# Key and value projections of the memory tokens as seven block products each, with the weight sums formed in place on GpSimd

## The diff under test

The memory is cut into 2x2 quarters, each weight matrix too, and each projection is formed by seven products P1 to P7 of quarter matrices (Strassen's scheme in the variant with shared sums) where eight were done. A key product is 16 matmuls of 128x128, a value product 4 matmuls of 128x512. GpSimd forms the sums of the memory quarters (three in free memory, one in place) and the sums of the weight quarters in place in the ring slots. ScalarE and VectorE write, add and subtract the products into K and V; GpSimd does some of these additions as well. The products take other places in the unit list than the blocks did: five value products instead of two blocks stand ahead of the mixer's output, `vP7` and `vP4` behind the cross scores. `used_up` for the value weights now follows `vP4`, and the first load of an expert's weights waits for `vP6` too, since its buffer holds the memory sums.

```diff
--- before.py
+++ after.py
...
     u += [("LT0", "A"), ("LT1", "A"), ("dqk2", "A"), ("dqk3", "A"), ("dv0", "A"), ("dv1", "A")] + [(f"memT{i}", "A") for i in range(4)]
-    u += [("M32", "A"), ("X32", "D"), ("km0", "A"), ("M64", "A"), ("sc0_0", "D"), ("sc0_1", "D"), ("X64", "D")]
-    u += [("km1", "A"), ("sc1_0", "D"), ("sc1_1", "D"), ("aT0", "A")]
+    u += [("M32", "A"), ("kP1", "A"), ("X32", "D"), ("kP2", "D"), ("M64", "A"), ("sc0_0", "D"), ("sc0_1", "D"), ("X64", "D")]
+    u += [("kP3", "A"), ("kP5", "A"), ("sc1_0", "D"), ("sc1_1", "D"), ("aT0", "A")]
     u += [("U0", "A"), ("U1", "A"), ("WT", "A"), ("sc2_0", "D"), ("sc2_1", "D"), ("S", "A"), ("O0", "A"), ("aT1", "A")]
-    u += [("WS", "D"), ("sc3_0", "D"), ("sc3_1", "D"), ("km2", "A"), ("aT2", "A"), ("O1", "A")]
-    u += [("km3", "A"), ("aT3", "A"), ("vm0", "A"), ("OD0", "A"), ("OD1", "A"), ("vm1", "A")]
+    u += [("WS", "D"), ("sc3_0", "D"), ("sc3_1", "D"), ("kP7", "D"), ("kP6", "D"), ("aT2", "A"), ("O1", "A"), ("vP1", "A")]
+    u += [("kP4", "D"), ("aT3", "A"), ("vP3", "A"), ("vP5", "A"), ("OD0", "A"), ("OD1", "A"), ("vP2", "D"), ("vP6", "D")]
     u += [("mixT0", "A"), ("mixT1", "D"), ("mixT2", "A"), ("mixT3", "D")]
...
     u += [("xq0", "A"), ("xq1", "A"), ("xs0", "D"), ("xq2", "A"), ("xs1", "D"), ("xq3", "A"), ("xs2", "D")]
-    u += [("xs3", "D"), ("vm2", "A"), ("bT", "A"), ("pT0", "A"), ("pT1", "A"), ("vm3", "A"), ("pT2", "A"), ("oT0", "A")]
+    u += [("xs3", "D"), ("vP7", "D"), ("bT", "A"), ("pT0", "A"), ("vP4", "D"), ("pT1", "A"), ("pT2", "A"), ("oT0", "A")]
     u += [("oT1", "A"), ("pT3", "A"), ("oT2", "A"), ("oT3", "A"), ("rw", "D")]
...
+        def quarter(mem3d, m, n, width):
+            return mem3d[:, 4 * m:4 * m + 4, n * width:(n + 1) * width]
+        memA = [[quarter(memT, k, m, P) for k in range(2)] for m in range(2)]
+        memS1, memS2, memS4 = (conv_out[:, 512 * i:512 * (i + 1)].rearrange("p (k t) -> p k t", k=4) for i in range(3))
+        memS3 = memA[1][0]
+        wkB = [[slots[(7 + k) % SLOTS][:, :, n * HALF:(n + 1) * HALF] for n in range(2)] for k in range(2)]
+        wvB = [[slots[(11 + k) % SLOTS][:, :, n * HALF:(n + 1) * HALF] for n in range(2)] for k in range(2)]
+        kC = [[quarter(km3, n, m, P) for n in range(2)] for m in range(2)]
+        vC = [[vm3[:, m, n * HALF:(n + 1) * HALF] for n in range(2)] for m in range(2)]
...
         mix_ready = sem("mix_ready")
+        mem_sums, wk_sums, wv_sums = sem("mem_sums"), sem("wk_sums"), sem("wv_sums")
+        km_added, vm_added, vm_copied = sem("km_added"), sem("vm_added"), sem("vm_copied")
         ln_ready = sem("ln_ready")
...
             sp.wait_ge(mix_ready, 4)
+            sp.wait_ge(unit_filled, UNIT_AT["vP6"] + 1)
             load_role(G0, 1, odd=True)
...
+            def combine_4(out, a, b, op, done):
+                for k in range(4):
+                    last = pool.tensor_tensor(out[:, k, :], a[:, k, :], b[:, k, :], op)
+                last.then_inc(done, 1)
+            pool.wait_ge(x_init, 1)
+            pool.wait_ge(act_emptied, emptied("memT3")[1])
+            pool.tensor_tensor(memS1, memA[1][0], memA[1][1], ALU.add).then_inc(mem_sums, 1)
+            pool.drain()
+            pool.tensor_tensor(memS2, memS1, memA[0][0], ALU.subtract).then_inc(mem_sums, 1)
+            pool.drain()
+            pool.tensor_tensor(memS4, memA[0][1], memS2, ALU.subtract).then_inc(mem_sums, 1)
+            pool.tensor_tensor(memS3, memA[0][0], memA[1][0], ALU.subtract).then_inc(mem_sums, 1)
+            pool.wait_ge(unit_filled, UNIT_AT["kP1"] + 1)
+            combine_4(wkB[0][0], wkB[0][1], wkB[0][0], ALU.subtract, wk_sums)
+            pool.drain()
+            combine_4(wkB[0][1], wkB[1][1], wkB[0][1], ALU.subtract, wk_sums)
+            pool.wait_ge(unit_filled, UNIT_AT["kP3"] + 1)
+            combine_4(wkB[1][1], wkB[1][1], wkB[0][0], ALU.subtract, wk_sums)
+            pool.drain()
+            combine_4(wkB[1][0], wkB[1][1], wkB[1][0], ALU.subtract, wk_sums)
+            pool.wait_ge(act_emptied, emptied("kP5")[1])
+            pool.tensor_tensor(kC[0][1], kC[0][1], kC[1][1], ALU.add)
+            pool.drain()
+            pool.tensor_tensor(kC[0][1], kC[0][1], kC[1][0], ALU.add).then_inc(km_added, 1)
+            pool.wait_ge(dve_emptied, emptied("kP6")[1])
+            pool.tensor_tensor(kC[1][1], kC[1][1], kC[1][0], ALU.add).then_inc(km_added, 1)
+            pool.wait_ge(unit_filled, UNIT_AT["vP1"] + 1)
+            combine_4(wvB[0][0], wvB[0][1], wvB[0][0], ALU.subtract, wv_sums)
...
-            for i in range(4):
-                root(i, rs16[:, 4 * i:4 * i + 4])
+            root(0, rs16[:, 0:4])
+            root(1, rs16[:, 4:8])
+            pool.drain()
+            combine_4(wvB[0][1], wvB[1][1], wvB[0][1], ALU.subtract, wv_sums)
+            pool.wait_ge(unit_filled, UNIT_AT["vP3"] + 1)
+            combine_4(wvB[1][1], wvB[1][1], wvB[0][0], ALU.subtract, wv_sums)
+            root(2, rs16[:, 8:12])
+            root(3, rs16[:, 12:16])
             pool.memset(y_sb, 0.0).then_inc(y_zero, 1)
             pool.memset(gpad, 0.0).then_inc(y_zero, 1)
+            pool.wait_ge(mix_ready, 4)
+            pool.wait_ge(act_emptied, emptied("vP5")[1])
+            combine_4(wvB[0][0], wvB[1][1], wvB[1][0], ALU.subtract, wv_sums)
+            pool.tensor_tensor(vC[0][1], vC[0][1], vC[1][1], ALU.add)
+            pool.wait_ge(dve_emptied, emptied("vP6")[1])
+            pool.drain()
+            pool.tensor_tensor(vC[0][1], vC[0][1], vC[1][0], ALU.add)
+            pool.tensor_tensor(vC[1][1], vC[1][1], vC[1][0], ALU.add).then_inc(vm_added, 1)
             root(4, rstd)
...
-            def empty_km(i):
-                empty(f"km{i}", km3[:, 2 * i:2 * i + 2, :], as3(2))
-            def empty_vm(i):
-                empty(f"vm{i}", vm3[:, i // 2, (i % 2) * HALF:(i % 2 + 1) * HALF])
...
             last.then_inc(act_emptied, 1)
-            empty_km(0)
+            empty("kP1", kC[1][0], as3(4))
             empty("M64", M1[64:128, :, 0:64], lambda ps: ps[64:128, :].rearrange("p (g s) -> p g s", g=PAIRS))
...
             diff_exp(0, 1)
-            empty_km(1)
+            empty("kP3", kC[0][1], as3(4))
+            empty("kP5", kC[1][1], as3(4))
             empty_aT(0)
...
             diff_exp(2, 1)
-            empty_km(2)
             empty_aT(2)
...
             diff_exp(3, 1)
-            empty_km(3)
+            empty("vP1", vC[0][0])
             empty_aT(3)
+            act.wait_ge(unit_filled, UNIT_AT["aT3"] + 1)
+            act.wait_ge(act_emptied, emptied("vP1")[1])
+            act.activation(vC[1][0], vC[0][0], ACT.Copy).then_inc(vm_copied, 1)
             load_gains("ln1")
-            empty_vm(0)
+            empty("vP3", vC[0][1])
+            empty("vP5", vC[1][1])
             empty_head_out("OD0", od_sb[:, 0:512], 2, 0, 512)
             empty_head_out("OD1", od_sb[:, 512:1024], 3, 1, 512)
-            empty_vm(1)
...
             act.dma_start(ranks, d["consts"][0:N_EXPERTS, K_RANK:K_END]).then_inc(ld_rank, 16)
-            empty_vm(2)
             empty("bT", ebias)
...
             empty_pT(1)
-            empty_vm(3)
             empty_pT(2)
...
-            def km_part(ps, i, j):
-                w, c = through(7, 8), 2 * i + j
-                for k in range(KC):
-                    last = pe.matmul(ps[:, j * SEQ:(j + 1) * SEQ], w(k)[:, c * P:(c + 1) * P], memT[:, k, :],
-                                     start=(k == 0), stop=(k == KC - 1))
-                return last
-            def km_unit(i):
-                channel_major(f"km{i}", through(7, 8), (2 * i, 2 * i + 1), memT)
-            def vm_unit(i):
-                token_major(f"vm{i}", memT, i // 2, through(11, 12), (i % 2) * HALF)
+            def key_product(name, a, b):
+                ps = begin(name)
+                for c in range(4):
+                    for k in range(4):
+                        last = pe.matmul(ps[:, c * P:(c + 1) * P], b[:, k, c * P:(c + 1) * P], a[:, k, :],
+                                         start=(k == 0), stop=(k == 3))
+                last.then_inc(unit_filled, 1)
+            def value_product(name, a, b):
+                ps = begin(name)
+                for k in range(4):
+                    last = pe.matmul(ps[:, :], a[:, k, :], b[:, k, :], start=(k == 0), stop=(k == 3))
+                last.then_inc(unit_filled, 1)
...
             arrived(8)
-            bank_km0 = begin("km0")
-            km_part(bank_km0, 0, 0)
+            key_product("kP1", memA[0][0], wkB[0][0])
...
             last.then_inc(unit_filled, 1)
-            km_part(bank_km0, 0, 1).then_inc(unit_filled, 1)
+            key_product("kP2", memA[0][1], wkB[1][0])
...
             last.then_inc(unit_filled, 1)
-            km_unit(1)
+            pe.wait_ge(mem_sums, 3)
+            key_product("kP3", memS4, wkB[1][1])
+            pe.wait_ge(wk_sums, 1)
+            key_product("kP5", memS1, wkB[0][0])
             scores(1)
...
             scores(3)
```

(53 more changed lines are left out.)

## The computation

```python
def mem_cross_attention(x, mem, wq, wk, wv, wo):
    B_, S_, D = x.shape
    M = mem.shape[1]
    q = (x @ wq).reshape(B_, S_, XA_HEADS, XA_DH)
    k = (mem @ wk).reshape(B_, M, XA_HEADS, XA_DH)
    v = (mem @ wv).reshape(B_, M, XA_HEADS, XA_DH)
    s = jnp.einsum('bshd,bmhd->bhsm', q, k).astype(jnp.float32) * (XA_DH ** -0.5)
    p = jax.nn.softmax(s, axis=-1)
    o = jnp.einsum('bhsm,bmhd->bshd', p.astype(v.dtype), v).reshape(B_, S_, D)
    return o @ wo

x = layer_norm(DEEPNORM_ALPHA * x + hybrid_mixer(x, ...), ln1_g[l], ln1_b[l])
x = layer_norm(DEEPNORM_ALPHA * x + mem_cross_attention(x, mem, ...), ln2_g[l], ln2_b[l])
x = layer_norm(DEEPNORM_ALPHA * x + moe_ffn(x, ...), ln3_g[l], ln3_b[l])   # top 4 of 32 experts
```

## Baseline

| what | value |
|---|---|
| median of the runs | 1212.0 us |
| the profiled execution, its span | 1213.8 us |
| TensorE matmul busy | 1058.9 us (87%) |
| TensorE weight load busy | 488.7 us (40%) |
| VectorE, ScalarE, GpSimd busy | 315.2, 187.9, 24.3 us |
| read from memory | 445.00 MB, 367 GB/s over the span |
| chain that ended last | TensorE 50%, DMA of the experts' down weights 41% |
| DMA rate, slices of 30.3 us | 139, 71, 173, 9, 209, 339, 328, 302 GB/s from 91 to 334 us, then 425 to 440 to near the end |

### Profiler output for the unedited kernel

How to read it: one execution, slowest core, us unless ns; L and a number is a source line. 1 busy time by engine, 2 the same in 40 slices (tenths; PEclk the granted TensorE clock), 3 DMA queues, 4 the chain that set the end, 5 groups by cost and what they waited for, 6 DMA issues and landing times.

```text
span 1213.8 us, 19629 instructions
## 1 busy us (share of the span) xinstructions
PE 1058.9 (87%) x7607; PEld 488.7 (40%) x7608; DVE 315.2 (26%) x993; ACT 187.9 (15%) x434; POOL 24.3 (2%) x34
## 2 busy tenths in 40 slices
PE   9999999999879889989797979796969696978786
PEld 7776874964423333323232323232323232323232
DVE  1757433212412212222121212122112121212122
ACT  0221431120111111111010101111101010101012
POOL 0110010100000000000000000000000000000000
PEclk9999999999889999999898989898989898989898
DMA  9743240587799999999999999999999999999996
GB/s 349 278 165 139 71 173 9 209 339 328 302 430 431 427 432 430 433 431 433 431 432 432 432 431 432 432 427 437 424 438 431 431 432 431 431 430 431 431 425 281
DMA packets 34953, 446.40 MB, mean 368 GB/s; under 512 B 5920, under 2 KB 6384, under 8 KB 19184
## 3 DMA queue, kind: packets, MB, share of 16 engines
q1 hardware_dynamic: 31040, 442.30, 86.3%
q10 hardware_dynamic: 3888, 3.76, 0.9%
HBM read 445.00 MB, written 1.05 MB: 367 GB/s over the span
## 4 chain that ended last, share of the span: by engine, by line
PE 50%; DMA 41%; DVE 4%; issue 2%; DVEq 1%; ACTq 1%; ACT 1%; POOLq 0%; SPq 0%; POOL 0%; PEldq 0%
DMA main<-in_exp_w_down_dram 41%; PE bank L1585 12%; PE bank L1648 10%; PE bank L1021 5%; PE bank L1031 5%; PE bank L1415 2%; PE bank L1335 2%; PE bank L1487 2%; PE bank L1627 1%; PE bank L1104 1%; PE bank L1577 1%; ACTq L919 1%; DVEq L2166 1%; DVE kst L2172 1%; DVE main L2159 1%
## 5 line engine op out<-in xcount | busy, mean ns | idle before, releaser
L1585 PE MATMUL bank<-main 128*32 128x512 f32 x3008 | 360.7, 633 | 106.8 <-DMA main<-in_exp_w_up_dram 96.5
L1585 PEld LDWEIGHTS bank<-main 128*32 128x32 f32 x3008 | 112.6, 116 | 350.7 <-issue 345.4
L1648 PE MATMUL bank<-main,kst 128*32 128x512 f32 x1504 | 181.7, 598 | 30.9 <-DMA main<-in_exp_w_down_dram 18.9
L2159 DVE TENSOR_TENSOR main<-bank,main 128x256 f32<-128x256 f32 x94 | 39.6, 422 | 550.3 <-PE bank L1627 550.3
L1532 PE MATMUL bank<-main 64*128 64x512 f32 x384 | 95.6, 615 | 0.8 <-ACT main L969 0.8
L944 ACT ACTIVATE main<-bank 128x512 f32<-128x512 f32 x46 | 27.5, 598 | 418.5 <-PE bank L1585 418.1
L1648 PEld LDWEIGHTS bank<-main,kst 128*32 128x32 f32 x1504 | 40.4, 109 | 105.0 <-issue 79.2
L1031 PE MATMUL bank<-main 128*128 128x512 f32 x176 | 77.0, 593 | 0.0
L1021 PE MATMUL bank<-main 128*128 128x256 f32 x288 | 63.5, 380 | 0.0
L1021 PEld LDWEIGHTS bank<-main 128*128 128x128 f32 x288 | 54.3, 190 | 7.6 <-issue 0.3
L1487 PE MATMUL bank<-main,kst 128*32 128x256 f32 x752 | 53.0, 394 | 2.0 <-DVE kst L2063 2.0
(11 more groups left out here) (325 smaller groups left out, 768.0 us busy)
## 6 DMA issues: line engine op xcount, KB each, us to landing
main<-in_exp_w_up_dram SPq DMA_DIRECT2D x28, 4096.0 KB, 33.3
main<-in_exp_w_down_dram SPq DMA_DIRECT2D x28, 4096.0 KB, 38.6
main<-in_exp_w_gate_dram SPq DMA_DIRECT2D x36, 2048.0 KB, 26.0
main<-in_exp_w_gate_dram SPq DMA_DIRECT2D x14, 4096.0 KB, 40.8
main<-in_exp_w_up_dram SPq DMA_DIRECT2D x7, 2048.0 KB, 14.8
main<-in_exp_w_down_dram SPq DMA_DIRECT2D x7, 2048.0 KB, 13.8
main<-in_w_in_dram SPq DMA_DIRECT2D x5, 2048.0 KB, 22.9
main<-in_w_in_dram SPq DMA_DIRECT2D x8, 512.0 KB, 9.8
```

Source lines behind the costliest of these rows:

```text
L1585: last = pe.matmul(gu_bank[at:at + CAP, :], xg_chunk(k), hidden, start=(k == 0), stop=(k == KC - 1))
L1648: last = pe.matmul(y_bank[at:at + CAP, :], hT[:, j, f, :], row(role, j)[:, h * HALF:(h + 1) * HALF], start=(f == 0 and pair == 0), stop=(f ...
L2159: return tt(dst, gT[:, :, w, :, :], b.unsqueeze(3).broadcast_to([P, 4, 2, CAP]), ALU.add)
```

## On the chip

Run time went up by 1.2%.

The changed kernel took 1227.36 us (median of four runs, 1224.95 to 1228.51), the kernel before 1212.23 us beside it: ratio 1.0121, interval 1.0107 to 1.0135, or 15 us slower. The time lies inside the range; the loss is over twice the 6 us forecast. The profiled execution is the fastest of the four (1224.95 us, span 1223.2 us).

The account below looks back on a forecast made before the run. TensorE bounds the kernel up to the expert loop, the weight stream within it. At best 1.5 us gained, against ScalarE and router weights 5 to 10 us later: net some 6 us slower, 1218 us, range 1208 to 1230.

Parts of the forecast that it names:

- The saving in products: Key and value projections: seven narrow products replace eight blocks, together about 6 us less TensorE time, saved behind the cross scores.
- GpSimd's sums: Sums of 1.24 us per 512 elements should each be ready in time, with up to 1 us lost where roots queue.
- The loads behind the cross scores: Next two expert loads, issued near 259 instead of 265.32, make ScalarE and router weights 5 to 10 us later.
- The 1.5 us that the saved value products should give: Behind the cross scores, 7 us saved give at best some 1.5 us, as fewer evictions queue at 264.66.

Follow-up runs that it names:

- the late release: The changed kernel with the two value weight slots given free only after the first cross output, not right after the fourth value product: 1219.04 us, ratio 1.0054.

## Review

### Why the prediction was right on the direction and wrong on the size

**The measured outcome.** The change made the kernel 15 us slower (1212.2 to 1227.4 us). Two causes account for most of it: GpSimd's additions hold VectorE's operations in the softmax of the mixer's attention, and loads of experts' weights that are asked for earlier hold up ScalarE's queue and the router's weights behind the cross scores. Between the profiles the loss is 7.0 us in the front stretch, ahead of the mixer's output, and 6.4 us behind the cross scores; the remaining 1.7 us of the medians' difference were not located. The two causes were undone in turn. With the value weights' slots given free later the kernel took 1219.0 us, 8.3 us less. With that, and without GpSimd's 32 additions that form the weight sums, it took 1213.0 us, the time of the kernel before (ratio 1.0008, 0.9994 to 1.0022). That last kernel has other keys and values and so 2944 gate and up products in its expert loop instead of 3008, so its median is no exact measure; its stretches ahead of the loop are: 62.2 us in front (60.6 before, 67.6 after) and 25.65 us behind the cross scores (25.65 before, 32.1 after).

**The saving in products: right.** The prediction had 6 us less of TensorE work, 0.9 us more of it ahead of the mixer's output and 7 us less behind the cross scores. TensorE was busy 1.3 us more in the front stretch, and 4.2 us less behind the cross scores although its first cross outputs there ran 2.4 us longer at a lower clock.

**GpSimd's sums: this step failed.** It said that each sum should be ready in time, with up to 1 us lost. The sums were ready: TensorE waited 0.2 us for one. What the sum of the prediction lacked is that GpSimd's additions hold VectorE. Beside them VectorE's scalings of SBUF data went from 169 to 556 ns (two elements) and from 348 to 858 ns (256 elements), and they are steps of the chain of the differential attention's softmax, for whose results TensorE waited 4.0 us directly and 2.3 us through ScalarE. The term put at 0 to 1 us measured 5.4 us (front stretch of 67.6 us with the weight sums and 62.2 without, in kernels otherwise alike up to there; 28 of the additions stand in that stretch). The other 1.7 us of the front's loss stayed: 0.65 us of more work for TensorE and 1.0 us of more idle time, which no run took apart. 35 such additions on GpSimd in the kernel before, which nobody reads, cost 2.3 us by themselves (1214.1 us), so it is GpSimd's work and not the wait for its results; why they cost less there than the 28 here was not separated. By the Trainium skill, page "SBUF — State Buffer", section "Who interferes with whom", VectorE and GpSimd share one pair of ports: a scaling can take that pair besides VectorE's own, and whichever of the two engines issues first then blocks the other for the whole instruction; an operation with two SBUF inputs meets GpSimd's reads too, and a reduction on this chip never does. The trace agrees in the main: the reduction stayed at 0.41 us and the addition with one input in PSUM at 0.55, one scaling took 1.32 us beside a sum of 1.27 us that began with it, and the combination of 128 elements from two SBUF inputs went from 352 to 772 ns, while that of 256 elements stayed at 0.48 us.

**The loads behind the cross scores: right in the cause, and right in size partly by luck.** The prediction had the next two expert loads issued before the burst of the sync engine's loads ends, ScalarE's transfers starved by it, ScalarE and the router's weights 5 to 10 us later, and 6 us net lost. The stretch grew by 6.4 us in the profile. Counted from its start, ScalarE's queue came free 3.7 us later (held 15.30 us for 11.59) and the router's weights 10.1 us later (26.4 us to land for 16.2). The 6.4 us add up otherwise than forecast: the first cross outputs began 2.2 us later, they took 6.09 us for 3.69 at a lower clock, and TensorE then lost 1.9 us more ahead of the output projection, waiting for the router's weights. Two runs show the cause: giving the slots free later brought the stretch back to 26.2 us and the kernel from 1227.4 to 1219.0 us, and in the kernel before, moving the last value unit forward so that those loads came 2 us earlier in the burst made the stretch 5.7 us and the kernel 9.1 us longer (1221.0 us) with no product changed. By the Trainium skill, page "DMA: Bandwidth & Descriptors", section "Queues, rings and completion order", each DMA engine takes turns between its queues by packets. By that rule, a queue of many small rows would advance slowly beside one of long rows; the late arrivals agree with it, while no run here counts the turns.

**The 1.5 us that the saved value products should give: this step failed too.** It left TensorE's clock out. With the loads late again, TensorE stood still for 6.0 us until ScalarE's queue was free. The first cross outputs then began 2.5 us earlier in their stretch than before, a little more than forecast, but they took 6.74 us for 3.69, with the granted clock at 1.2 GHz (0.50) for most of them. The 3.05 us lost outweighed the 2.5 us won. The stretch took 26.2 and 25.65 us in two kernels with 7 us less of products, and 25.65 us before.

**The rest.** The profiled execution of the changed kernel was its fastest, 2.4 us under the median. In the kernel with the late release the profile shows the clock falling behind the waits of the front as well (0.72 and 0.57 in the mean of two stretches), and that front was 2.5 us longer. The mean granted clock of the changed kernel was 0.952 in that fastest execution and 0.945 to 0.946 in the three that took 1226.4 to 1228.5 us. That the same falls of the clock make up the difference fits, but it is not shown: no profile of a slower execution of the changed kernel was taken.

### What to carry to other kernels

Before moving work to GpSimd, look for VectorE's SBUF-to-SBUF scalings and two-input operations on the path of TensorE's next step: here 28 additions of 1.28 us beside such a path, on an engine busy 2% of the time before, cost some 5 us. A semaphore that releases a large load is part of the schedule of every small load in flight; when a change moves it, look at what the other queue's transfers and the engine that issues them are waiting for. Before counting a saving on TensorE, ask which engine ends the wait behind it, and what the clock will be when it ends.

### What the runs showed of the hardware

A dma_start on ScalarE's queue can hold the engine itself: 11.59 us before, 15.30 us after, while evictions that were ready stood behind it. Where two loads of 2 MB were asked for 2 us earlier in a burst, the 128 KB of router weights (rows of 128 bytes) landed 25.3 us after their issue and not 16.2, and the kernel took 9 us more. A two-element operation of VectorE took up to 1.32 us for 0.17 to 0.23 when GpSimd added two SBUF tensors beside it. TensorE's granted clock fell from 2.4 to 1.2 GHz within standstills of 10 and of 6 us, and in one profile also behind waits of about 2 us in a stretch already full of short ones, where in another profile of the same instructions it did not.
